# Embedding branch and modulation chunks moved into other stages, with four smaller reorderings

### Which function is being tuned?

```python
u = rms_norm(h, ln_pre_mix); proj = u @ w_in            # first block
...
g_log = -exp(a_log) * softplus(a_b + dt_bias); beta = sigmoid(b_b)
o_b = gated_delta_rule(qb, kb, vb, g_log, beta)
...
f = rms_norm(h, ln_pre_ffn)
f = (silu(f @ w_ffn_gate) * (f @ w_ffn_up)) @ w_ffn_down
h = h + rms_norm(f, ln_post_ffn)
e = rms_norm(p @ w_ple, ln_ple)                         # p: 256 x 256
h = h + sigmoid(h @ w_ple_gate) * e

m = silu(cond) @ mod_w + mod_b                          # second block, both layers
o_cf = silu(layernorm(dwconv(v * sigmoid(gate))))       # conformer part of the even mixer
out = sum over experts of gate_col * ((silu(t @ wg) * (t @ wu)) @ wd)
```

### What was edited?

- Embedding branch: its load, transposes, projection and norm move into the stage of the hidden projection (transposes behind pair 3, projection behind pairs 8 and 9, norm behind pairs 11 and 13); its weights come as a 23rd unit of that feed. The gate projection is a stage with the final add beside it, by tiles. The stages of their own are gone.
- Modulation chunks: two instead of five in the scalars' stage, with the decay sums behind them; two behind the products in each group's decay stage; three in each inverse stage. The feed's run-ahead can be limited to fewer slots, and the rest is loaded when the next stage begins.
- Norms with eight tiles: VectorE squares five tiles instead of three, ScalarE three instead of five, and TensorE sums them in another order.
- Even mixer: the last modulation chunk goes ahead of the last pair of tiles, and ScalarE's Silus ahead of that pair's copies.
- Overflow loop: the waits for the output banks move from the end of an iteration to the place where the next one writes them.

```diff
         for j in units:
             self.load(sp, source(0, j))
 
-    def run(self, sp, matmuls_done, done, per_iteration=0, before=None):
+    def run(self, sp, matmuls_done, done, per_iteration=0, before=None, most_ahead=SLOTS):
...
     FOURTH = T // 4
-    by_vector = (1, 3, 5)
+    by_vector = (0, 1, 3, 5, 7)
+    order = (0, 1, 3, 2, 5, 4, 6, 7)
+    assert tiles == len(order)
     with ExitStack() as mem:
...
             def _(pe):
-                for c in range(tiles):
+                for c in order:
                     if c in by_vector:
                         pe.wait_ge(squared_v, sum(1 for b in by_vector if b <= c))
                     else:
                         pe.wait_ge(squared_a, sum(1 for b in range(c + 1) if b not in by_vector))
                     for g in range(4):
                         last = pe.matmul(total[32 * g:32 * g + 32, :], kit.c("ones")[:, 0:32], sq[:, c, g * FOURTH:(g + 1) * FOURTH],
-                                         start=c == 0, stop=c == tiles - 1)
+                                         start=c == order[0], stop=c == order[-1])
                 last.then_inc(summed, 1)
                 pe.wait_ge(inverted, 1)
                 for g in range(4):
                         copy_output((n - 7) // 2)
 
 
-MOD_CHUNKS = ((0, 1, 2, 3, 4), (5, 6, 7, 8), (9, 10, 11))
+MOD_CHUNKS = ((0, 1), (2, 3), (4, 5, 6), (7, 8), (9, 10, 11))
 
 
 def modulation_chunk(kit, pe, used, b, bank):
...
             for b in chunks:
-                if b == chunks[-1]:
-                    pe.wait_ge(g_ready, 1)
-                    pe.matmul(totals, kit.c("ones"), g[:, 0, :], start=True, stop=True)
-                    pe.matmul(sums[:, 0, :], kit.c("tri_f"), g[:, 0, :], start=True, stop=True)
-                    pe.matmul(sums[:, 1, :], kit.c("tri_f"), g[:, 1, :], start=True, stop=True).then_inc(sums_ready, 1)
-                modulation_chunk(kit, pe, used, b, kit.bank[4 + b // 4])
+                modulation_chunk(kit, pe, used, b, kit.bank[4])
+            pe.wait_ge(g_ready, 1)
+            pe.matmul(totals, kit.c("ones"), g[:, 0, :], start=True, stop=True)
+            pe.matmul(sums[:, 0, :], kit.c("tri_f"), g[:, 0, :], start=True, stop=True)
+            pe.matmul(sums[:, 1, :], kit.c("tri_f"), g[:, 1, :], start=True, stop=True).then_inc(sums_ready, 1)
 
         @block.scalar
...
             act.activation(ln[:, :, :], one[:, :, :], ACT.Ln).then_inc(log_ready, 1)
+            act.wait_ge(used, 2 * len(chunks))
+            act.copy(staged[:, 0, 0:2 * P], kit.bank[4][:, 0:2 * P]).then_inc(drained, 1)
             act.wait_ge(copied, 1)
             act.activation(egc[:, :, :], gc[:, :, :], ACT.Exp).then_inc(exp_ready, 1)
             act.activation(kdec[:, 0, :], kdec[:, 0, :], ACT.Exp).then_inc(exp_ready, 1)
-            act.wait_ge(used, 8)
-            act.copy(staged[:, 0, :], kit.bank[4][:, :]).then_inc(drained, 1)
-            act.wait_ge(used, 10)
-            act.copy(staged[:, 1, 0:P], kit.bank[5][:, 0:P]).then_inc(drained, 1)
 
         @block.vector
         def _(dve):
...
             dec, kb, eg = new2("decay_t", 2), new2("k_beta_t", 2), new2("exp_rows", 1)
-            with stage(nc, "rows_ready", "args_ready", "exp_ready", "kb_ready", "products_ready", "v", "qe_sem") as (
-                    block, rows_ready, args_ready, exp_ready, kb_ready, products_ready, vsem, qe_sem):
+            with stage(nc, "rows_ready", "args_ready", "exp_ready", "kb_ready", "products_ready", "v", "mod_used", "mod_drained") as (
+                    block, rows_ready, args_ready, exp_ready, kb_ready, products_ready, vsem, mod_used, mod_drained):
+                first_bank_of = lambda b: kit.bank[2 + b - first_chunks[0]]
+
+                @block.sync
+                def _(sp):
+                    kit.feed.run(sp, mod_used, [j + 1 for j in range(2 * len(first_chunks))], most_ahead=SLOTS - 2 * len(first_chunks))
+
...
                         last.then_inc(products_ready, 1)
+                    for b in first_chunks:
+                        modulation_chunk(kit, pe, mod_used, b, first_bank_of(b))
 
                 @block.vector
...
                     act.activation(dec[:, 1], dec[:, 1], ACT.Exp).then_inc(exp_ready, 1)
+                    for b in first_chunks:
+                        act.wait_ge(mod_used, 2 * (b - first_chunks[0]) + 2)
+                        at = b % 4 * P
+                        act.copy(kit.staged[:, b // 4, at:at + P], first_bank_of(b)[:, at:at + P]).then_inc(mod_drained, 1)
         e, d, pm, am = new("inverse_t", 2), new("inverse", 2), new("below", 2), new("a_joined", 2)
         bcast = lambda name: kit.c(name).unsqueeze(1).broadcast_to([P, 4, P])
...
 
-                for b in chunks[0:2]:
-                    modulation_chunk(kit, pe, mod_used, b, bank_of(b))
+                modulation_chunk(kit, pe, mod_used, chunks[0], bank_of(chunks[0]))
                 below(0, 0)
                 below(0, 1)
-                later = list(chunks[2:])
+                later = list(chunks[1:])
                 for level in range(1, 7):
                     for t in range(2):
...
+    done.insert(first, first + 3)
+    FOURTH = T // 4
     with ExitStack() as mem:
         sg = mem.enter_context(kit.sb("silu_gate", [P, 2, T]))
-        with stage(nc, "pair_ready", "silu_ready", "hidden_ready", "zeroed", *norm.SIGNALS) as (
-                block, pair_ready, silu_ready, hidden_ready, zeroed, *norm_signals):
+        rstd = mem.enter_context(kit.sb("rstd", [P, FOURTH]))
+        total, root = kit.bank[6][:, 0:FOURTH], kit.bank[4][:, 0:T]
+        with stage(nc, "pair_ready", "silu_ready", "hidden_ready", "zeroed", "p_loaded", "p_turned", "p_copied", "ple_ready", "ple_copied", "ple_squared",
+                   "ple_summed", "ple_mean", "ple_root", "ple_inverted", "ple_spread", *norm.SIGNALS) as (
+                block, pair_ready, silu_ready, hidden_ready, zeroed, p_loaded, p_turned, p_copied, ple_ready, ple_copied, ple_squared,
...
+                    pe.wait_ge(p_loaded, 16)
+                    for j in range(2):
+                        for t in range(2):
+                            last = pe.transpose(kit.bank[6][:, (2 * j + t) * P:(2 * j + t + 1) * P], ple.tokens[:, t, j * P:(j + 1) * P], kit.c("ident"))
+                    last.then_inc(p_turned, 1)
+
+                def ple_tile(j):
+                    pe.wait_ge(p_copied, 1)
+                    if j >= 2:
+                        pe.wait_ge(ple_copied, j - 1)
+                    for k in range(2):
+                        last = pe.matmul(kit.bank[4 + j % 2][:, 0:T], ple_unit[:, k, j * P:(j + 1) * P], ple.turned[:, k, :], start=k == 0, stop=k == 1)
+                    last.then_inc(ple_ready, 1)
+
+                def ple_sums():
+                    for c in range(DC):
+                        pe.wait_ge(ple_squared, c + 1)
+                        for g in range(4):
+                            last = pe.matmul(total[32 * g:32 * g + 32, :], kit.c("ones")[:, 0:32], ple.squares[:, c, g * FOURTH:(g + 1) * FOURTH],
+                                             start=c == 0, stop=c == DC - 1)
+                    last.then_inc(ple_summed, 1)
+
+                def ple_spread_roots():
+                    pe.wait_ge(ple_copied, DC)
+                    pe.wait_ge(ple_inverted, 1)
+                    for g in range(4):
+                        last = pe.matmul(root[:, g * FOURTH:(g + 1) * FOURTH], kit.c("ident")[:, 32 * g:32 * g + 1].broadcast_to([P, P]),
+                                         rstd[:, :], start=True, stop=True)
+                    last.then_inc(ple_spread, 1)
+
                 n = 0
                 for w in widths:
+                    if n == first:
+                        ple_unit = feed.arrive(pe, (2, D))
                     gate = feed.arrive(pe, (DC, w))
...
                         last.then_inc(pair_ready, 1)
+                        if n == first - 5:
+                            turn_p()
+                        if n in (first, first + 1):
+                            for j in range(4):
+                                ple_tile(4 * (n - first) + j)
+                        if n == first + 3:
+                            ple_sums()
+                        if n == first + 5:
+                            ple_spread_roots()
                         n += 1
 
             @block.scalar
             def _(act):
+                act.dma_start(ple.tokens, ple.source.rearrange("(t p) d -> p t d", p=P)).then_inc(p_loaded, 16)
                 for n in range(done[-1]):
                     act.wait_ge(pair_ready, n + 1)
                     if n >= 2:
                         act.wait_ge(hidden_ready, n - 1)
                     act.activation(sg[:, n % 2, :], kit.bank[n % 2][:, 0:T], ACT.Silu).then_inc(silu_ready, 1)
+                    if n in (first, first + 1):
+                        for j in range(4 * (n - first), 4 * (n - first) + 4):
```

(163 more changed lines are left out.)

### What does the profiler show before the change?

How to read it: one execution, slowest core, us unless ns; L and a number is a source line. 1 busy time by engine, 2 the same in 40 slices (tenths; PEclk the granted TensorE clock), 3 DMA queues, 4 the chain that set the end, 5 groups by cost and what they waited for, 6 DMA issues and landing times. The chain is left out here.

```text
span 2609.4 us, 32536 instructions
## 1 busy us (share of the span) xinstructions
PE 2308.0 (88%) x13329; PEld 1593.3 (61%) x13329; DVE 975.9 (37%) x2007; ACT 503.6 (19%) x972; POOL 74.0 (3%) x79
## 2 busy tenths in 40 slices
PE   7999878898999689999787979877959999879996
PEld 6888777787888544454674445433437567745553
DVE  1466134312000259995575231100031455234232
ACT  0133411101000120012321021000022666121111
POOL 0000022102000000000000001000010000000000
PEclk9999989998999789999887989999979999989998
DMA  8443463146642412564101339999852222479995
GB/s 251 145 131 118 151 215 98 49 147 260 194 151 80 152 46 86 183 202 158 49 1 41 137 113 374 399 397 409 304 190 86 71 81 75 170 306 398 391 397 207
DMA packets 239090, 483.71 MB, mean 185 GB/s; under 512 B 13234, under 2 KB 192484, under 8 KB 209636
## 3 DMA queue, kind: packets, MB, share of 16 engines
q1 hardware_dynamic: 218304, 439.36, 47.3%
q0 software_dynamic: 6480, 23.60, 2.4%
q10 hardware_dynamic: 14164, 18.76, 2.2%
HBM read 454.94 MB, written 26.74 MB: 185 GB/s over the span
## 5 line engine op out<-in xcount | busy, mean ns | idle before, releaser
L1897 PE MATMUL bank<-hn,weights 128*128 128x512 f32 x640 | 280.0, 598 | 2.3 <-ACT hn L403 2.3
L1897 PEld LDWEIGHTS bank<-hn,weights 128*128 128x128 f32 x640 | 121.7, 191 | 153.4 <-issue 152.4
L1971 DVE SCALAR_TENSOR_TENSOR conv_sum<-mixer_then_weights_ahead,vec,conv_sum 128x572 f32<-128x572 f32 x240 | 175.0, 823 | 0.0
L569 PE MATMUL bank<-u,weights 128*128 128x256 f32 x768 | 170.8, 379 | 0.9 <-PEq L192 0.9
L3499 PE MATMUL bank<-hn,weights 128*128 128x512 f32 (+1 forms) x512 | 169.2, 488 | 0.0
L569 PEld LDWEIGHTS bank<-u,weights 128*128 128x128 f32 x768 | 144.8, 190 | 24.1 <-issue 5.4
L1530 PE MATMUL bank<-u,weights 128*128 128x256 f32 x704 | 154.5, 383 | 1.0 <-DVE u L384 1.0
L1530 PEld LDWEIGHTS bank<-u,weights 128*128 128x128 f32 x704 | 135.4, 192 | 19.9 <-issue 1.1
L3499 PEld LDWEIGHTS bank<-hn,weights 128*128 128x128 f32 x512 | 96.0, 190 | 65.3 <-issue 58.4
L3650 DVE SCALAR_TENSOR_TENSOR x_both<-bank,mod_later,x_both 128x256 f32<-128x256 f32 x144 | 63.1, 480 | 163.4 <-PE bank L2732 161.1
L2354 PE MATMUL bank<-mixer_then_weights_ahead,weights 128*128 128x512 f32 x256 | 111.4, 595 | 0.0
(11 more groups left out here) (569 smaller groups left out, 3283.3 us busy)
## 6 DMA issues: line engine op xcount, KB each, us to landing
weights<-in_mod_w SPq DMA_DIRECT2D x48, 1024.0 KB, 7.8
weights<-in_w_in SPq DMA_DIRECT2D x36, 1024.0 KB, 5.2
weights<-in_moe_w_gate SPq DMA_DIRECT2D x36, 1024.0 KB, 21.3
weights<-in_moe_w_up SPq DMA_DIRECT2D x36, 1024.0 KB, 22.1
weights<-in_moe_w_down SPq DMA_DIRECT2D x36, 1024.0 KB, 20.8
weights<-in_ab_w_in SPq DMA_DIRECT2D x20, 1024.0 KB, 5.4
mixer_then_weights_ahead<-in_moe_w_gate SPq DMA_DIRECT2D x20, 1024.0 KB, 29.6
mixer_then_weights_ahead<-in_moe_w_up SPq DMA_DIRECT2D x20, 1024.0 KB, 30.7
```

The lines of the kernel that those rows point to most:

```text
L569: last = pe.matmul(bank(n), unit[:, k, m * P:(m + 1) * P], x(k), start=k == 0, stop=k == ktiles - 1)
L1897: last = pe.matmul(tile_bank(n)[:, :], unit[:, k, lane * P:(lane + 1) * P], hn[:, k, :], start=k == 0, stop=k == DC - 1)
L1971: ins = dve.scalar_tensor_tensor(s, x, w, s, ALU.mult, ALU.add)
```

### How long did it take before?

| | before |
|---|---|
| median of 3 runs | 2610.16 us (2607.94 to 2615.74) |
| profiled execution: time, span | 2611.23 us, 2609.4 us |
| granted TensorE clock, mean | 0.944 |
| busy PE (matmul) | 2308.0 us, 88% |
| busy DVE, ACT, POOL | 975.9 us 37%, 503.6 us 19%, 74.0 us 3% |
| HBM read, written | 454.94 MB, 26.74 MB; 185 GB/s over the span |

### What did the forecast say?

TensorE, busy for 88% of the span, was taken to bound the kernel. Terms 15 + 16.5 + 4.5 + 6 + 3.5 = 45.5 us, taken as 44, gave 2566 us, range 2554 to 2582.

### Faster or slower?

Run time went down by 2.4%.

| | before | after |
|---|---|---|
| median | 2611.0 us (2607.94 to 2615.74, 4 runs) | 2550.1 us (2549.12 to 2550.76, 4 runs) |
| ratio, 95% interval | | 0.9763 (0.9748 to 0.9777) |
| profiled execution: time, span | 2611.23, 2609.4 us | 2550.76, 2549.0 us |
| granted TensorE clock, mean | 0.944 | 0.950 |

A forecast was written before the change was run, and what follows sets the result against it.

The forecast's parts named there:

- the decay stages grow by about 2 us each; net 15 us: Modulation chunks: scalars' stage ends some 19 us earlier, later decay stages each grow about 2 us; net gain 15 us.
- 6.25 us of idle time ahead of the transposes: End of the scalars' stage: the next stage starts at 341.14, 6.25 us after the last modulation chunk.
- Embedding branch: Around the hidden and gate projections: 23 and 4 us go, about 10.5 us of TensorE work returns; net 16.5 us.
- The two large terms: Embedding branch: its terms were 23 us out before the gate projection, 4 us out behind, about 10.5 us back.
- TensorE's work in the hidden projection: Embedding branch: about 10.5 us returns there, 7.5 for a quarter of the gate projection, 3 for transposes and norm.
- the end behind the gate projection: Embedding branch: VectorE's adds alone behind the gate projection go but some 0.8 us; 4 us gained.
- Overflow loop: Overflow loop: three waits of 1.4 us for the copy and one at its start go; 3.5 us gained.
- Conformer: Conformer's end: eight Silus on ScalarE hold the stage 5.00 us after TensorE's last mod chunk; run earlier, 4.5 us gained.
- Norms: Norms: two squares fewer on ScalarE give 0.6 us in six narrow, 1.1 us in three wide; 6 us with some loss.
- The rival: Whole kernel: denser stream lowers granted clock from 0.944 to 0.925, adding 47 us, about 2613 us; chance of slower 0.02.

### Why the forecast had the direction right, but stopped 16 us short

**The main cause of the outcome: two moves that let TensorE work where it had stood idle.** The moved modulation chunks no longer hold the scalars' stage and fill idle time of the decay stages; the embedding branch's load, copies and norm run beside the hidden projection instead of ahead of the gate projection. With these two moved and all else as before, the kernel took 2572.3 us beside 2613.5, so they give 41 us of the 61. The traces part them: the stretch from the scalars' stage to the norm behind the attention's output lost 23.5 us, the embedding branch 18.9 us net. Norms, conformer and overflow loop share the rest.

**The step that failed most: "the decay stages grow by about 2 us each; net 15 us" for the chunks.** The forecast took 19 us off the scalars' stage, gave 4 us back in the decay stages, and had no term for TensorE's clock. Measured were 23.5 us, and these 8.5 us more are half of what the forecast was short by. The idle time was forecast nearly right: in this stretch it fell from 50.0 to 33.3 us, by 16.7. What was left out is the time of the matmuls, which fell by another 6.8 us for the same 2130 records. The stretch before and after (us from the span's start; its length; busy time and records of TensorE, its weight loads, VectorE, ScalarE and GpSimd; granted clock, DMA share, GB/s):

```profile
309.24:593.29 284.05, 234.02 (x2130) 213.93 (x2130) 87.11 (x166) 40.02 (x74) 36.10 (x28) 0.93 0.42 134
309.98:570.55 260.57, 227.27 (x2130) 207.35 (x2130) 88.08 (x166) 40.56 (x76) 36.62 (x28) 0.97 0.47 150
```

By places: the transposes behind the scalars' stage started 20.4 us sooner relative to its first matmul (19 had been said), and behind that nothing was given back on the whole; another 3.1 us were gained. In the decay stages TensorE had stood idle for 3.5 us while VectorE finished, and the two chunks went into this hole. In the second group of heads (two rows of before, one of after):

```profile
430.33 0.69 DVE L1346 TENSOR_TENSOR attn_t<-bank,decay_t 128x512 f32<-128x512 f32 x1
431.58 5.37 PE L1193 MATMUL bank<-weights,cond 128*32 128x128 f32 x128 [3.55 <-PEq L192]
...
406.27 3.70 PE L1201 MATMUL bank<-weights,cond 128*32 128x128 f32 x128
```

There the way from the first transpose to the inverse stage grew from 14.25 to 15.14 us, 0.9 us and not 2. The inverse stage, in turn, lost one of the two chunks ahead of its first product. And the clock came back around the moved chunks: in the stretch from 309 to 345 us the granted clock was 0.69 of full speed before and 0.95 after. The rows of the kernel after and of the one with the chunks back show it in one operation: sixteen records of transposes took 1.94 us behind 1.75 us of idle time and 3.54 us behind 5.50 us, the higher and the lower of the engine's two levels, 2.4 and 1.2 GHz. That is the clock gate of the Trainium skill (TensorE: Matmul & The Clock Gate, What's actually happening), which has these two levels and no third; the trace agrees, with 121 against 221 ns a record.

**Why the stage had ended so late.** The forecast took 6.25 us of idle time ahead of the transposes as a fact without a cause. The cause is SyncE: ahead of the meeting of the engines it had to issue the next stage's weights, six units ahead, and the last two of these issues could begin only when the last chunk had freed their slots. The transfers ran at 348 GB/s from 320 to 341 us, and these two issues took 5.41 us. The last ended at 340.70, and the transposes began at 341.14. With the chunks back in their old places and a run-ahead of four units instead of six, the idle time was 0.66 us instead of 5.50, and the kernel took 2567.65 us instead of 2575.53. So 7.9 us, about a third of what the chunks gave, could have been had by not loading ahead so far.

**How firm the 23.5 us are.** In five kernels with the chunks moved, the stretch took 260.2, 260.5, 260.6, 265.7 and 267.4 us, with the same instructions; the two long ones ran it partly at the low clock (their transposes took 3.60 us, behind 1.76 us of idle time as in the others), with 33.0 us of idle time against 33.3 in the kernel after. With the chunks and the run-ahead as before it took 284.1 and 284.6. So some 15 to 17 us of idle time went whatever the clock's course (48.4 us of it with the chunks back, 50.0 before), and the rest, 7 to 9 us in the kernel after, is busy time that goes with the clock. In the kernel after all four executions lie within 1.7 us; the two profiled executions at the low clock were each the slowest of their four (2576.05 against a median of 2572.26, 2577.89 against 2569.82). What decides the clock's course from one execution to the next, no run here shows.

**Embedding branch: right in mechanism, 16.5 forecast, 18.9 measured.** The two large terms were exact (23.0 us between last add and gate projection). TensorE's work in the hidden projection cost 9.5 us instead of 10.5, and the end behind the gate projection gave 5.4 us instead of 4: of these 1.2 us are the projection itself, 29.39 us for 30.61. With the branch alone put back, the stretch from the feed-forward's norm to the norm behind the gate projection was 20.2 us longer again; the time rose by 19.7 us by the medians and 16 us by the ratios to the kernel before.

**Overflow loop: mis-sized by an error of adding.** The forecast had three waits of 1.4 us and one at the loop's start and made 3.5 us of them; in the trace of before these are 4.3 and 2.0 us. With the waits put back the loop took 6.8 us more (90.93 us against 85.86, and a start 1.73 us later). The iterations went from 24.87 to 23.18 us, some 0.25 us more than the wait itself.

**Conformer: 4.5 us forecast, 4.6 measured at the stage's end**, and 1.6 us more in the transposes behind it, which took 5.43 us instead of 7.05 since TensorE had not stood idle for 4.50 us. The kernel with the two large moves alone, where the Silus are at their old place, had both back: 4.50 us of idle time, and 7.23 us for the transposes. The reordering was not tried alone.

**Norms: 6 us forecast, 3.5 to 4.4 measured.** The forecast had given each of six narrow norms 0.6 us and each of three wide ones 1.1 us, whether or not ScalarE loads a table ahead of its squares. A table load of 1.28 us, the ~1283 ns of the Trainium skill (ScalarE: Activation LUTs, What ACT_TABLE_LOAD costs), stands ahead of ScalarE's squares in five of them, and there taking two squares away gained 0.5 to 1.4 us. In the narrow ones without it the split only changed which engine is last: ScalarE's five squares had been done 1.71 us behind the first square, VectorE's five are done after 1.77 us, and the mean came 2.15 us behind the first square before the change of split and 2.21 us after. With the old split put back alone, the four norms without a load were 0.05 to 0.4 us shorter.

**The rival pointed the wrong way.** A lower clock from the denser stream had been named as the way to a slower time. The granted clock rose from 0.944 to 0.950, and TensorE's busy time fell by 11.4 us with the same number of matmuls. In the rows above the low clock stood behind idle stretches of 4.50 to 6.25 us, and filling these paid twice; the sum had no term for the second payment. That all of the 11.4 us came this way is not shown: 6.8 us lie in the stretch of the moved chunks, 1.6 us in the transposes behind the conformer, 1.2 us in the gate projection.

### What carries over to other kernels?

Price an idle stretch of the bounding engine with what follows it: here matmuls behind 4 to 6 us of waiting ran at the lower clock, and 11 of the 61 us were busy time of TensorE and not idle time. Ahead of a meeting of all engines, look at the engine that issues the transfers: loading far ahead into busy queues can hold the stage, and a shorter run-ahead is a change of one constant. Work moved into a stage whose end another engine sets costs only what is longer than that engine's remainder, so compare the two durations before adding the moved time: two chunks of 3.70 us, put into 3.55 us of idle time, cost 0.9 us.

### What had not been expected of the hardware

An issue of a 1 MB transfer took little of SyncE's time when few transfers were under way (two in 1.00 us at 324.34 in the kernel after), and some 2.5 to 3 us when the transfers ran at 350 GB/s (two in 5.04 us and four in 11.87 us with the chunks back). At that rate 1 MB takes 3.0 us to move, so the issue seems to wait for room behind the transfers ahead of it; what exactly it waits for, no run here shows. And the same instructions, behind the same 1.76 us of idle time, took 1.94 us in one kernel and 3.60 us in another whose matmuls had been slow earlier in the stretch. An account of a few us in such a place, read from a single trace, is not safe.
